# The final norm's weights on three of four token tiles: from VectorE to GpSimd

## The diff under test

The products of tiles 0, 1 and 2 with the norm's weights are moved from DVE to POOL, which issues them behind its wait for the last gathers. DVE keeps the adds of all tiles and the product of tile 3, which now waits until POOL's three products are done. ACT's program is as before.

```diff
@@ block.gpsimd, at its end
                 for j in range(GB):
                     pool.wait_ge(x_in[j], last * (16 * len(range(j, NE, GB))) + 16)
 
+                pool.wait_ge(gain_in, 16)
+                for c in range(TT - 1):
+                    pool.wait_ge(squared, c + 1)
+                    pool.tensor_tensor(h[:, c, :], h[:, c, :], fin_g, ALU.mult).then_inc(gained, 1)
+
@@ block.vector
                 dve.wait_ge(gain_in, 16)
 
-                def gain(c):
-                    dve.wait_ge(squared, c + 1)
-                    dve.tensor_tensor(h[:, c, :], h[:, c, :], fin_g, ALU.mult).then_inc(gained, 1)
-
                 for c in range(TT):
                     dve.wait_ge(got[c], 16)
                     for j in range(2):
@@
                         dve.scalar_tensor_tensor(out=h[:, c, :], in0=yg[c][:, j, :], scalar=M["weights"][:, j, c:c + 1], in1=h[:, c, :],
                                                  op0=ALU.mult, op1=ALU.add).then_inc(added, 1)
-                    if c:
-                        gain(c - 1)
 
                 dve.wait_ge(squared, TT)
                 dve.tensor_scalar(ss[0][:, :], ss[0][:, :], 1.0 / D, EPS, ALU.mult, ALU.add).then_inc(fin, 1)
-                gain(TT - 1)
+                dve.wait_ge(gained, TT - 1)
+                dve.tensor_tensor(h[:, TT - 1, :], h[:, TT - 1, :], fin_g, ALU.mult).then_inc(gained, 1)
                 dve.wait_ge(fin, 1)
                 dve.reciprocal(inv[:, :], ss[0][:, :]).then_inc(fin, 1)
```

## The computation

```python
# end of the first block
    h = h + y.reshape(B, S, D)            # y: each token's two experts, weighted
    return rmsnorm(h, final_norm_g)       # h * rsqrt(mean(h*h) + eps) * g

# beginning of the second block (x is what the first returned)
    h = rms_norm(x, norm_gain[layer])
    proj = h @ w_in[layer]
```

## Where the time went without the edit

| what | value |
|---|---|
| time, median of 3 runs | 1495.76 us (1493.64 to 1497.22) |
| the profiled execution's own time | 1492.32 us |
| its span in the profile | 1490.6 us, at a mean granted TensorE clock of 0.935 |
| busy share of the span | PE 87%, DVE 38%, ACT 32%, POOL 11% |
| 816 to 837 us (the tail) | DVE busy 16.34 us, ACT 10.62, POOL 3.63, PE 0.79 of 21.00 |

### Its profile

One profiled execution on the slowest core, in us unless ns is written; L12 is line 12 of the kernel. 1 busy time (PEld: TensorE's weight loads), 2 busy tenths in 40 slices (PEclk: granted clock), 3 DMA queues, 4 the chain that ended last, 5 costly groups with the idle time before them and its releaser, 6 DMA issues. The chain is left out here.

```text
span 1490.6 us, 24357 instructions
## 1 busy us (share of the span) xinstructions
PE 1301.6 (87%) x10315; PEld 1005.7 (67%) x10315; DVE 562.5 (38%) x1002; ACT 478.0 (32%) x790; POOL 165.7 (11%) x197
## 2 busy tenths in 40 slices
PE   5999899559995949998875599999989989899988
PEld 4888655249984835554443498888877767666668
DVE  3332111576544232322222613344438762522222
ACT  4223244720224331111111524455536542211120
POOL 4000011010004002221211001122200000000030
PEclk9999899779997969998998699999999999999989
DMA  4331000000014748999996445322233027113011
GB/s 142 113 113 57 1 0 0 15 1 4 4 60 167 290 181 316 388 380 391 396 401 253 120 145 129 97 85 85 85 60 84 5 83 255 57 57 113 0 57 57
DMA packets 92647, 195.53 MB, mean 131 GB/s; under 512 B 9670, under 2 KB 73244, under 8 KB 79612
## 3 DMA queue, kind: packets, MB, share of 16 engines
q1 hardware_dynamic: 86604, 183.48, 36.1%
q0 software_dynamic: 5360, 8.40, 1.8%
q10 hardware_dynamic: 576, 2.10, 0.4%
HBM read 185.27 MB, written 16.81 MB: 136 GB/s over the span
## 5 line engine op out<-in xcount | busy, mean ns | idle before, releaser
L1744 PE MATMUL hidden_ps<-w_gate,gathered_t 128*64 128x256 f32 x432 | 113.1, 422 | 25.1 <-DMA w_up<-exp_w_up_dram 25.1
L1744 PE MATMUL hidden_ps<-w_up,gathered_t 128*64 128x256 f32 x432 | 113.2, 422 | 0.0
L1744 PEld LDWEIGHTS hidden_ps<-w_gate,gathered_t 128*64 128x64 f32 x432 | 63.3, 152 | 61.7 <-issue 34.1
L1306 PE MATMUL wo_ps<-w_out_high,wo_x_high 128*128 128x256 f32 x256 | 75.2, 294 | 19.2 <-POOL wo_x_low L1347 19.2
L414 PE MATMUL proj_ps<-block_in_high,w_in_low 128*128 128x512 f32 x232 | 90.5, 390 | 0.0
L414 PE MATMUL proj_ps<-block_in_low,w_in_high 128*128 128x512 f32 x232 | 90.5, 390 | 0.0
L414 PE MATMUL proj_ps<-block_in_high,w_in_high 128*128 128x512 f32 x232 | 90.4, 390 | 0.0
L462 DVE TENSOR_TENSOR w_in_low<-w_in_raw,w_in_high 128x2048 fp32r<-128x2048 f32 x20 | 45.9, 2293 | 116.8 <-ACT w_in_high L454 116.8
L414 PE MATMUL gate_ps<-block_in_high,gate_w_high 128*128 128x512 f32 x192 | 79.7, 415 | 11.0 <-DVE gate_w_low L462 11.0
L414 PE MATMUL gate_ps<-block_in_low,gate_w_high 128*128 128x512 f32 x192 | 76.6, 399 | 0.0
L414 PE MATMUL gate_ps<-block_in_high,gate_w_low 128*128 128x512 f32 x192 | 76.4, 398 | 0.0
(11 more groups left out here) (451 smaller groups left out, 3182.7 us busy)
## 6 DMA issues: line engine op xcount, KB each, us to landing
w_gate<-exp_w_gate_dram SPq DMA_DIRECT2D x27, 1024.0 KB
w_up<-exp_w_up_dram SPq DMA_DIRECT2D x27, 1024.0 KB
w_down<-exp_w_down_dram SPq DMA_DIRECT2D x27, 1024.0 KB
w_in_raw<-w_in_dram SPq DMA_DIRECT2D x20, 1024.0 KB, 5.6
slot_scratch_and_keys<-w_in_dram SPq DMA_DIRECT2D x14, 1024.0 KB, 5.3
vb<-w_in_dram SPq DMA_DIRECT2D x6, 1024.0 KB, 5.5
gate_w_raw_odd<-w_in_dram SPq DMA_DIRECT2D x6, 1024.0 KB, 5.9
slot_scratch_and_keys<-exp_w_gate_dram SPq DMA_DIRECT2D x5, 1024.0 KB
```

The source lines that it names most:

```text
L1306: m = pe.matmul(banks[n % nb][:, 0:UNIT], x[a][k][:, c * P:(c + 1) * P], wts.parts(u, k, slice(0, UNIT))[b], start=(k == 0 and a + b == 0) ...
L1744: x = pe.matmul(g_bank[e % 2][a * CAP:(a + 1) * CAP, 0:DE], xT[e % 2][:, k, :], w[:, k, :], start=(k == 0), stop=(k == KC - 1))
```

## Measured

The kernel needs nearly the same time, 0.3% more.

The kernel with the change takes 1498.03 us (median of 19 runs, 1493.17 to 1501.23), the kernel before 1492.97 us (19 runs, 1489.27 to 1497.22). The ratio is 1.003 with a 95% interval of [1.002, 1.0041]: slower by about 4.5 us, 3.0 to 6.1 (the medians lie 5.06 us apart).

What follows compares the result with a forecast made beforehand. DVE was taken to bound the tail: adds (10.2 us) and POOL products (7.2) in turn, then 1.04 + 1.22 + 1.04 and 0.5 of hand-overs, 4 to 5 us later; from 1495.6 to 1500.3 us, range 1497.0 to 1502.5.

Steps and rivals of the forecast that it cites:

- DVE bounds the tail, and the change can free at most 2.4 us of it: Tail: DVE's adds and products set its length; only the products of tiles 0 and 1 delay the last add.
- A POOL product takes some 2.4 us: Tail: each of three moved products takes 2.4 us, between twice 1295 ns and half of 4.36 us.
- Adds and products run in turn: Tail: DVE adds (10.2 us) and POOL products (7.2 us) don't overlap, so they end at 834.7.
- The rival, that the adds don't exclude POOL: Tail: POOL's products run beside the adds, gain and wait cancel, time stays at 1495.6 us; chance of same 0.25.
- The tail's own chain becomes 4 to 5 us longer: Tail: adds, POOL products, then tile 3's square, product and gained square end about 838.5, 5 us later, or 4.
- The hand-overs behind it: Tail, among tile 3's square, product and gained square: some 0.5 us in all.
- The case that it gave 4 us: Tail: the last POOL product comes behind the last add and hides tile 3's square; loss about 4 us.
- What sets the end is that chain: Tail's end: adds and products, then tile 3's square, product and gained square, end at about 838.5; nothing was added after.
- Nothing behind the barrier takes it back: After the tail's barrier: the loss of about 4 to 5 us is not recovered later in the kernel.

## Looking back

### Why the prediction was right, and where it missed

The prediction said slower, by 4.5 us against the times then known, to 1500.3 us (1497.0 to 1502.5). The kernel takes 1498.03 us, 1.003 times [1.002, 1.0041] the time before. The direction came out for the reason given, adds and products in turn. That the size came out, 4.56 us in the tail, is luck in part: the chain's growth was put too high by 1.1 us or more, POOL's closing at the barrier was not in the sum and cost 1.62, and the two nearly cancel.

Times below are counted from the start of DVE's first add in the tail; the last factor is the last result of the norms that the second block waits for.

**The main cause of the loss** is that the products did not get off the path. With three of them on POOL the last factor is ready at 20.29 us in place of 17.35, and these 2.94 us are about two thirds of the 4.56 us by which the tail grew; the other 1.62 us are POOL's closing at the barrier. A DVE add and a POOL product, both with two inputs in on-chip memory, run in turn: beside a product an add took 3.24 us in place of 1.28, and beside an add a product took 3.32 in place of 2.34. So a product on POOL either holds up adds or stands behind them, and three POOL products of 2.34 us are in the path where two DVE products of 1.22 were. The path grew by less than their difference mostly because tile 3's sum of squares, 1.3 us of it before, now runs beside POOL's last product.

Two alterations, alone and together, show that the turns keep the work on the path. The second block begins at 23.17 us with the change as it is, at 22.56 with POOL's products allowed to start before its gathers have landed, at 21.32 with writes that read nothing in place of the products, and at 17.70 with both, where 18.61 was the time before the change. The writes go to other buffers than the products did, but products with no buffer in common take turns, too: in a late stretch of the kernel before, one of 2.29 us on DVE and one of 1.3 on POOL took 3.31 and 3.34.

Counted in the order of these runs, the 4.56 us have three parts. 1.85 us are turns: they came back with writes in place of the products. 1.08 us is what the last factor was still late with those writes (18.43 against 17.35), because POOL waits for its gathers to land before it starts, 7.8 us after the first add, and ACT's sums queue behind its work; with the writes ahead of that wait the last factor came 3.34 us sooner. The remaining 1.63 us are POOL's closing at the barrier (1.62 in the trace of the change itself). In another order the parts have other sizes: the early start alone gave back 0.61 us, since it made three adds wait in place of one, and an earlier DRAIN on POOL alone, which takes the closing away, gave back 0.42, since it let the products begin only behind all adds.

Point by point:

- *DVE bounds the tail, and the change can free at most 2.4 us of it.* DVE's adds and products, with ACT's square of tile 3 behind the last add, did bound it. The 2.4 us is a fair limit: with writes in place of the products and an early start the last factor came 2.26 us earlier than before the change. No run with real products freed anything.
- *A POOL product takes some 2.4 us.* It took 2.34 alone, against 1.22 on DVE. The Trainium skill, page "GPSIMD Engine Reference", section "4.1 Engine selection", puts an elementwise operation with two inputs at about twice VectorE's time; the trace has 1.92 times.
- *Adds and products run in turn.* Right, for a `scalar_tensor_tensor` too, which the trace before had not shown. The rival, that the adds don't exclude POOL, falls by the 3.24 us add. The Trainium skill, page "SBUF — State Buffer", section "Who interferes with whom", says that a DVE instruction with two SBUF inputs contends with a GpSimd instruction that reads SBUF and not with one that only writes it. Both halves agree with these runs: an add of 1.28 us became 3.24 beside a POOL product and stayed at 1.28 beside POOL's writes.
- *The tail's own chain becomes 4 to 5 us longer.* Mis-sized: 2.94 us. Adds and products were put end to end at 17.4 us, and the last product ended at 16.62: it takes 2.34 us, not 2.4, and at each change of turn the one that had waited then took 0.1 to 0.2 us less than alone. The hand-overs behind it, put at 0.5 us, took 0.27. The case that it gave 4 us, the last product behind the last add, is the one that came about, because POOL began only behind seven adds; the prediction had not asked when POOL could begin.
- *What sets the end is that chain.* This step failed: the prediction put nothing behind the chain. All engines meet at the barrier, and POOL, now busy until 16.62 us, comes to it last, by a DRAIN that ends 5.3 us behind its last work and 1.6 us behind DVE's own. It cost 1.62 us on top, which hid that the chain had been put too high. With no product moved, a wait and a write of 0.09 us that bring POOL to its closing late delayed the second block by 1.68 us.
- *Nothing behind the barrier takes it back.* Nothing did. From the second block's start to the end of the span it is 654.7 us before (1490.6 - 835.88) and 656.15 after (1494.6 - 838.45). In the five other kernels, whose code is the same from there on, it is 653.8 to 657.3 without following the length of the tail, so the 1.4 us between the two are not put down to the change.

### What to carry to other kernels

Before handing elementwise work to GpSimd "beside" VectorE, look in the trace for a place where two such instructions with inputs in on-chip memory already meet: if each grows by about what the other still had to run, the work is moved onto a slower engine and not off the path. Then ask when the other engine can begin, and when it has to be done: an engine that used to be early at a barrier may have a long closing that nobody saw. A long instruction in a row of equal ones (3.24 us among 1.28) can be a wait, as here, though the profile calls it busy.

### What the runs showed of the hardware that was not expected

- POOL's DRAIN at the end of this block, which has indirect gathers and scatters from POOL, took 5.3 us before the change, though the last gathers had landed when it began, and ended 5.3 to 5.4 us behind POOL's last work in the other kernels: behind three products, behind writes, and behind one write of 64x1. Once a DRAIN had gone before the products, the closing one ended 0.1 us behind the last of them, as it did at the end of the program, where products on POOL have no gathers or scatters with them. The 5.3 us are no constant of gathers: where the block ahead of the experts ends in three of them, the DRAIN ended 2.4 us behind the last one's issue (552.71 to 555.1 us). What POOL does in this time no trace here shows.
- The turns alternate: when an add waited for a product or a product for an add, the one that waited went next, not the engine that had just finished. So an early start made it worse for the adds (16.38 us in place of 12.11). Where neither had waited for the other, the record's start does not tell who goes first: an add that started 0.03 us ahead of a product took 3.46 us, and the product its 2.35.
- POOL writes of 128x1280 float32 took 1.16 to 1.17 us each beside adds that stayed at 1.28 us.
